# First projection by blocks of 128 features, with modulation weights loaded in that order and their row sums formed by TensorE

### What is the reference?

```python
mod_lat = jnp.split((jax.nn.silu(c) @ ada_w[i] + ada_b[i])[:, None, :], MOD_CHUNKS, axis=-1)
h_lat = _modulate(x_lat, norm1_g[i], mod_lat[0], mod_lat[1])
    # _rmsnorm(x, gain) * (1 + scale) + shift; shift = chunk 0, scale = chunk 1
y_lat = _sgu_mixer(h_lat, sgu_w_in[j], ...)
    # z = _gelu(h @ w_in); u, v = z[..., :2048], z[..., 2048:]
```

### Which lines change?

- The host lays out the first 16 `ada` tiles anew: tiles 2j and 2j+1 hold chunks 0 and 1 for the 128 features of block j, all 1024 rows. The first eight tiles of `w_v` are laid out so that tile j holds the 128 rows of block j and 1024 columns.
- `XT` is loaded first, then two `ada` tiles and one `w_v` tile for each block.
- `front_sums(j)`: TensorE itself multiplies the `ada` tiles by silu(c), 16 matmuls with one moving column for each block. `front_modulation(j)` on VectorE adds the bias and makes the gain of that block.
- `front_block(j)`: 24 matmuls add block j to eight output tiles in four banks, two tiles in a bank; ScalarE empties the banks after block 7, two tiles at a time.
- VectorE's 16 multiply-and-adds of `ada_f` are gone; the `wL` of the first eight tiles is made by VectorE whole, without GpSimd.
- The 20 following `ada` tiles are spread anew: 8 in `w_v` (loaded at tiles 12 to 15, two each; 12 before) and 12 in `w_u` (8 before).
- The dummy products of the front become one batch of 32, ahead of the norm.

```diff
+            sp.dma_start(XT[:, :, :], xt_d).then_inc(s_x, 16)
+            def load_front(j):
+                for m in (2 * j, 2 * j + 1):
+                    sp.dma_start(ada_f[FRONT_AT[m]][:, :], ada_d[m]).then_inc(s_front[m], 16)
+            for j in range(4):
+                load_front(j)
+                load(stream_dram["w_v", 0], 0, 0, j, first=True)
+            load_front(4)
+            load_front(5)
+            load(stream_dram["w_v", 0], 0, 1, 0)
...
-            for t in range(16):
-                if t >= RAW:
-                    load(stream_dram["w_v", 0], 0, t // 4, t % 4)
-                if t in ADA_W_V:
+            for t in range(8, 16):
+                load(stream_dram["w_v", 0], 0, t // 4, t % 4)
+                if t > 11:
                     load_ada(ada_s, m)
-                    m += 1
+                    load_ada(ada_s, m + 1)
+                    m += 2
...
@@ ScalarE @@
+            split_high(0, 0, 0)
+            root(0)
+            for j in range(KT):
+                split_high(0, (j + 1) // 4, (j + 1) % 4)
+                act.wait_ge(s_xn, j + 1)
+                nc.scalar.activation(hH[:, j, :], sq[:, j, :], ACT.Identity, bias=modcol(0, 0, j, 1)).then_inc(s_hH, 1)
...
@@ VectorE @@
-            for m in range(KT + 3):
-                ada_front(m)
-            modulations(1, (1,), O[3], (0,))
...
+            for j in range(KT):
+                front_modulation(j)
+                if j == 0:
+                    dve.wait_ge(s_rstd, 1)
+                scaled(0, j)
...
+                    low_front(j + 1)
+                low_h(0, j)
...
@@ TensorE @@
+            def front_sums(j):
+                if j > 1:
+                    pe.wait_ge(s_xn, j - 1)
+                bank = O[3 * (1 - j % 2)]
...
+                for c in range(2):
+                    for k in range(KT):
+                        at, m = (2 * (k % 4) + c) * P, 2 * j + k // 4
+                        ins = mm(bank[:, 2 * j + c:2 * j + c + 1], ada_f[FRONT_AT[m]][:, at:at + P], csT[:, k:k + 1],
+                                 start=(k == 0), stop=(k == KT - 1))
...
+            def front_block(j):
+                def place(t):
+                    return ring[t // 2][:, t % 2 * T:t % 2 * T + T]
+                def high(t):
+                    mm(place(t), wH[j % RAW][:, t * P:t * P + P], hH[:, j, :], start=(j == 0 and t % 2 == 0), stop=False)
+                    mm(place(t), wL[j % RAW][:, t * P:t * P + P], hH[:, j, :], start=False, stop=False)
+                def low(t):
+                    return mm(place(t), wH[j % RAW][:, t * P:t * P + P], hL[:, j, :], start=False,
+                              stop=(j == KT - 1 and t % 2 == 1))
...
             pe.wait_ge(s_const, 6)
-            pe.wait_ge(s_acc, 4)
-            keep_clock(12)
-            modulations(acc_f, 0, 1, KT, O[3])
+            keep_clock(32)
             for j in range(KT):
                 mean(0, j)
-            keep_clock(6)
-            pe.wait_ge(s_acc, ADA_FRONT - 3)
-            keep_clock(5)
+            pe.wait_ge(s_silu, 1)
+            front_sums(0)
             spread(0)
-            keep_clock(2)
-            modulations(acc_f, 1, 2, ADA_FRONT, O[3][:, KT:])
-            keep_clock(4)
+            pe.wait_ge(s_bank_a, 4)
+            for j in range(KT):
+                if j < KT - 1:
+                    front_sums(j + 1)
+                front_block(j)
...
-                    first_tiles(W_V, 0, s_bank_a, 0, 2)
-                    for t in (2, 3):
-                        pe.wait_ge(s_bank_a, t + 1)
-                        tile_product(W_V, 0, t, ring[t], hH, hL)
-                    stage("w_v", 0, s_bank_a, 0, lo=4)
+                    for t in range(8, 12):
+                        pe.wait_ge(s_bank_a, 4 + 2 * (t - 7))
+                        tile_product(W_V, 2, t - 8, ring[t - 8], hH, hL)
+                    stage("w_v", 0, s_bank_a, 0, lo=12)
```

More of the change, by code:

```diff
@@ L195, in build @@
         s_silu = sem("s_silu")
+        s_modf = sem("s_modf")
+        s_ft = sem("s_ft")
         s_ada = [sem(f"s_ada{x}") for x in range(4)]
@@ L218, in build @@
         s_rstd = sem("s_rstd")
-        s_first_l = sem("s_first_l")
-        s_first_r = sem("s_first_r")
         s_xn = sem("s_xn")
@@ L278, in build @@
         ADA_SLOTS = tuple(s for s in range(12) if s % 3 < 2)
-        ADA_W_V = tuple(t for t in range(16) if t % 4 < 3)
+        FRONT_AT = (8, 9, 10, 11, 0, 1, 2, 3, 4, 5, 6, 7, 12, 13, 14, 15)
         ADA_W_OUT = (4, 5, 7, 8)
@@ L314, in _ @@
                 sp.dma_start(dst, src).then_inc(s_first, 16)
[L315 to L320, removed]
+            sp.dma_start(XT[:, :, :], xt_d).then_inc(s_x, 16)
[8 more added lines that the diff above has]
+            load(stream_dram["w_v", 0], 0, 1, 0)
+            load_front(6)
+            load(stream_dram["w_v", 0], 0, 1, 1)
+            load_front(7)
+            load(stream_dram["w_v", 0], 0, 1, 2)
+            load(stream_dram["w_v", 0], 0, 1, 3)
             for dst, src in small_loads:
@@ L323, in _ @@
             m = ADA_FRONT
-            for t in range(16):
-                if t >= RAW:
-                    load(stream_dram["w_v", 0], 0, t // 4, t % 4)
-                if t in ADA_W_V:
+            for t in range(8, 16):
+                load(stream_dram["w_v", 0], 0, t // 4, t % 4)
+                if t > 11:
                     load_ada(ada_s, m)
-                    m += 1
+                    load_ada(ada_s, m + 1)
+                    m += 2
             for t in range(16):
                 load(stream_dram["w_u", 0], W_U, t // 4, t % 4)
-                if t < 8:
+                if t < 12:
                     load_ada(ada_s, m)
@@ L393, in low_second @@
                                         ALU.subtract).then_inc(s_l1, n)
[L395 to L399, removed]
             pool.wait_ge(s_acc, ADA_FRONT)
@@ L410, in _ @@
                 if layer == 0:
[L411 to L415, removed]
+                    low_second(0, 2, 0, 9)
+                    for s in range(1, 4):
+                        low_second(0, 2, s)
+                with pool.Fori(3 * (1 - layer), (end - base) // 4) as i:
                     for s in range(4):
@@ L450, in norm @@
                 root(n)
[L451 to L454, removed]
                 if n < NORMS - 1:
@@ L478, in _ @@
             act.wait_ge(s_const, 6)
-            norm(0)
+            split_high(0, 0, 0)
[4 more added lines that the diff above has]
+                nc.scalar.activation(hH[:, j, :], sq[:, j, :], ACT.Identity, bias=modcol(0, 0, j, 1)).then_inc(s_hH, 1)
             for layer in range(LAYERS):
@@ L483, in _ @@
                     warm()
-                    with act.Fori(0, 16 // 4) as i:
+                    for q in range(4):
+                        if q < 3:
+                            act.wait_ge(s_ft, q + 1)
+                        else:
+                            act.wait_ge(s_pe, KT)
+                        nc.scalar.activation(UV[:, SGU_FT + 2 * q:SGU_FT + 2 * q + 2, :].rearrange("p a t -> p (a t)"),
+                                             ring[q][:, :], ACT.Gelu).then_inc(s_bank_a, 2)
+                        if q < 2:
+                            split_high(0, 2, q + 1)
+                    with act.Fori(2, 16 // 4) as i:
                         for s in range(4):
@@ L680, in low_first, with low_front @@
                                         wH[s % RAW][:, 0:HALF].bitcast(fp32), ALU.subtract).then_inc(s_l0, n)
[L682 to L686, removed]
+            def low_front(j):
+                dve.wait_ge(s_h, j + 1)
+                nc.vector.tensor_tensor(wL[j % RAW][:, :], raw[j % RAW][:, :], wH[j % RAW][:, :].bitcast(fp32),
+                                        ALU.subtract).then_inc(s_l0, 1)
             def low_tile(base, i, s):
@@ L707, in add_ada @@
                     nc.vector.scalar_tensor_tensor(a, tile[:, :], w, a, ALU.mult, ALU.add).then_inc(s_acc, 1)
-            def ada_front(m):
-                dve.wait_ge(s_front[m], 16)
-                add_ada(acc_f, m // KT, ada_f[m], m, m % KT)
             def ada_tile(place, sums, x, m):
@@ L804, in _, with front_modulation, columns @@
             dve.wait_ge(s_silu, 1)
-            for m in range(KT + 3):
-                ada_front(m)
-            modulations(1, (1,), O[3], (0,))
[L808 to L811, removed]
-            dve.wait_ge(s_x, 16)
[L813 to L823, removed]
+            def front_modulation(j):
+                def columns(of):
+                    return of[:, 0:2 * KT].rearrange("p (c j) -> p j c", c=2)[:, j, :]
+                dve.wait_ge(s_modf, j + 1)
+                bank = O[3 * (1 - j % 2)]
+                after(step(nc.vector.tensor_tensor(columns(mod), bank[:, 2 * j:2 * j + 2], columns(adab), ALU.add)))
+                after(step(nc.vector.scalar_tensor_tensor(gs[:, 0, j:j + 1], modcol(0, 1, j, 1), 1.0, n1[:, j:j + 1],
```

(64 more changed lines are left out.)

### What does the profiler show before the change?

The page is one execution under the profiler, slowest core; times in us unless marked ns, Lnnn a source line. Parts: engine busy times, 40 slices in busy tenths (PEclk is TensorE's granted clock), DMA queues, the critical chain, the costliest instruction groups (busy, mean ns, idle before and its releaser), DMA issues.

```text
span 1924.4 us, 38569 instructions
## 1 busy us (share of the span) xinstructions
PE 1891.0 (98%) x13356; PEld 1694.0 (88%) x13356; DVE 1527.0 (79%) x2601; ACT 924.4 (48%) x1484; POOL 407.0 (21%) x205
## 2 busy tenths in 40 slices
PE   6999999999999999999999999999999999999998
PEld 6999999998888888888889899999888878888887
DVE  6876599957998888888886569994898888886555
ACT  3464444545555544444445444454555544444444
POOL 1544468820000000000003358870000000000000
PEclk8999999999999999999999999999999999999999
DMA  8855445555544445478883345455554454545553
GB/s 320 323 200 204 137 166 181 178 184 208 208 174 168 172 173 174 174 269 320 323 299 121 110 165 175 175 185 188 206 209 166 171 174 172 172 173 191 190 194 131
DMA packets 104182, 376.43 MB, mean 196 GB/s; under 512 B 12464, under 2 KB 12464, under 8 KB 103856
## 3 DMA queue, kind: packets, MB, share of 16 engines
q1 hardware_dynamic: 103680, 373.43, 54.6%
q0 software_dynamic: 432, 2.10, 0.3%
HBM read 374.43 MB, written 1.05 MB: 195 GB/s over the span
## 4 chain that ended last, share of the span: by engine, by line
PE 55%; issue 18%; POOL 15%; DMA 4%; DVE 4%; ACT 2%; SPq 1%; POOLq 0%; DVEq 0%; ACTq 0%
PE O L1530 12%; PE O L1532 12%; PE O L1531 12%; POOL wL L405 9%; PE ring L1496 7%; POOL wL L392 6%; PE ring L1498 4%; DMA raw<-in_u 3%; PE ring L1240 2%; PE ring L1241 2%; PE ring L1242 2%; ACT wH L434 2%; DVE wL L691 2%; PE ring L1472 2%; PE O L1472 1%
## 5 line engine op out<-in xcount | busy, mean ns | idle before, releaser
L434 ACT ACTIVATE wH<-raw 128x1024 fp32r<-128x1024 f32 x608 | 645.0, 1061 | 915.5 <-DMA raw<-in_v 376.8
L691 DVE TENSOR_TENSOR wL<-raw,wH 128x1024 fp32r<-128x1024 f32 x416 | 509.4, 1225 | 238.1 <-ACT wH L434 232.2
L1240 PE MATMUL ring<-hX,wH 128*128 128x256 f32 x1512 | 433.0, 286 | 5.3 <-DVE wL L679 3.8
L1241 PE MATMUL ring<-hX,wH 128*128 128x256 f32 x1512 | 427.6, 283 | 0.0
L1242 PE MATMUL ring<-hX,wL 128*128 128x256 f32 x1512 | 427.6, 283 | 0.0
L1530 PE MATMUL O<-wH,gateH 128*128 128x512 f32 x1024 | 406.5, 397 | 0.8 <-DVE gateL L1122 0.4
L1532 PE MATMUL O<-wH,gateL 128*128 128x512 f32 x1024 | 400.0, 391 | 0.0
L1531 PE MATMUL O<-wL,gateH 128*128 128x512 f32 x1024 | 398.8, 389 | 0.0
L1496 PE MATMUL ring<-hX,wH 128*128 128x512 f32 x1024 | 367.5, 401 | 0.0
L1240 PEld LDWEIGHTS ring<-hX,wH 128*128 128x128 f32 x1512 | 289.8, 192 | 7.6 <-POOL wL L405 2.7
L1241 PEld LDWEIGHTS ring<-hX,wH 128*128 128x128 f32 x1512 | 290.0, 192 | 0.1
(11 more groups left out here) (177 smaller groups left out, 2167.7 us busy)
## 6 DMA issues: line engine op xcount, KB each, us to landing
raw<-in_u SPq DMA_DIRECT2D x256, 512.0 KB, 3.4
raw<-in_v SPq DMA_DIRECT2D x256, 512.0 KB, 3.5
ada_v<-in_ada SPq DMA_DIRECT2D x40, 512.0 KB, 4.9
raw<-in_w_in SPq DMA_DIRECT2D x32, 512.0 KB, 4.4
raw<-in_w_q SPq DMA_DIRECT2D x32, 512.0 KB, 3.5
ada_s<-in_ada SPq DMA_DIRECT2D x20, 512.0 KB, 5.1
ada_f<-in_ada SPq DMA_DIRECT2D x16, 512.0 KB, 11.1
raw<-in_w_out SPq DMA_DIRECT2D x16, 512.0 KB, 3.5
```

Of the source, the lines that this page charges most:

```text
L434: nc.scalar.activation(wH[s % RAW][:, :], raw[s % RAW][:, :], ACT.Copy).then_inc(s_h, 1)
L691: nc.vector.tensor_tensor(wL[s % RAW][:, :], raw[s % RAW][:, :], wH[s % RAW][:, :].bitcast(fp32), ALU.subtract).then_inc(s_low, 1)
L1240: mm(bank[:, 0:T], a, xH[:, k0 + k, :], start=(first and k == 0), stop=False)
L1241: mm(bank[:, 0:T], a, xL[:, k0 + k, :], start=False, stop=False)
```

### How fast was the old version?

| | before |
|---|---|
| median of 3 runs | 1925.36 us (1922.24 to 1926.13) |
| profiled execution, its own time / span | 1926.24 us / 1924.4 us |
| PE busy | 1891.0 us (98%) |
| DVE busy | 1527.0 us (79%) |
| ACT busy | 924.4 us (48%) |
| POOL busy | 407.0 us (21%) |
| bytes moved | 376.43 MB, mean 196 GB/s |
| `ada_f` tiles: from issue to landing | 11.1 us (median of 16) |
| granted TensorE clock, mean | 0.992 |

### What did the forecast say?

TensorE, no longer transfers, was taken to bound the front: eight tiles at about 69 us against 64.3, 4.7 us later, plus 1 to 2 us of waits afterwards, about 6 us more: 1931.5 us, between 1923 and 1939.

### Faster or slower?

Change in run time: +1.6%.

The changed kernel takes **1956.07 us** (median of 4 runs, 1953.62 to 1958.6) against 1924.85 us for the kernel before in the same comparison: ratio **1.0162, 95% interval 1.0148 to 1.0175**, 31.2 us slower. The forecast was 1931.5 us, range 1923 to 1939.

The account below looks back on a forecast made before the run.

Parts of the forecast that it names:

- a stretch at half clock: In the front, as at 20 to 31 us before: would add 3 to 6 us, not included in the 1931.5 us.
- The start of the products: After dummies, means, sums of block 0, the spread and sums of block 1: first block product at about 24 us.
- The 64 instructions of the dummy products: At the start of the front: from 2 us, at 0.14 to 0.18 us each, ending near 12.5 us.
- the 32 of the norm's means: In the front after the dummy products: 32 instructions for the means take 3.6 us.
- the sums of blocks 0 and 1: On TensorE before the first block product: 3.7 us for each of the two blocks.
- The count of the sums: Per block on TensorE: 16 matmuls, 32 instructions, 3.7 us; eight blocks 29 us, more than their products' 22.8 us.
- sums and products of a block: In the front: TensorE needs 6.5 us for each block.
- the first eight output tiles: End of the front's blocks: done at about 69 us against 64.3 before, 4.7 us later.
- Transfers no longer limit in the front: Per block, 1.57 MB of transfers take 3.8 us, while TensorE needs 6.5 us.
- Waits behind the blocks: Paired modulation tiles at tiles 12 to 15 and four more for VectorE in the next stage: 1 to 2 us.

### Why the kernel became 31 us slower, and where the prediction failed

**Main cause: the column sums moved to TensorE hold its granted clock down, and the products pay.** The sums are 128 float32 matmuls (256 instructions) with one moving column. From 20 to 88 us TensorE was busy all the time, at a mean granted clock of 0.66 (between 1.2 and 2.4 GHz), against 0.91 before; the 24 products of a block took 4.4 to 5.3 us in seven of the eight blocks, where full clock makes it 2.85 us. With the same 256 instructions moving 128 equal columns, and nothing else changed but where the results are read, the clock was 1.00 there and the kernel took 1937.03 us: 19.0 of the 31.2 us were gone although each instruction did more. A lack of breaks is not the cause: with 128 columns TensorE was busy for all of the 44 us from 20 to 64 us, at 1.00.

**The step that failed** is the price of the clock: the prediction named a stretch at half clock as an aside worth 3 to 6 us, left it out of the forecast, and added up all sums and products at the full-clock rate. By the run with 128 columns it was worth 19.0 us. The trace of the kernel before had the warning: it ran at 0.50 from about 19 to 32 us, with TensorE fully busy, on one-column means and then on dummy products. The fall came after 1 us of idle time and 16 one-column instructions, so that trace left open which of the two had brought it down.

The Trainium skill ("TensorE: Matmul & The Clock Gate", Part 1) says that the clock gate is set by how busy TensorE has been recently. Busy in the sense of the profile was not enough here: 68.00 of 68 us at 0.66.

**The start of the products: direction right, 3.6 us off.** Forecast at about 24 us, measured at 27.6 us (35.7 before). The 64 instructions of the dummy products were quicker than forecast (8.9 us, done at 10.9), the 32 of the norm's means took 3.6 us as forecast; the sums of blocks 0 and 1 took 5.9 and 6.8 instead of 3.7 us each, mostly at half clock. With 128 columns the first product came at 23.6 us, which is no clean hit either: the dummies were earlier than forecast, and the first sums slower (5.5 us).

**The count of the sums: right.** The forecast of 32 instructions and 3.7 us for the sums of one block, more than its 2.85 us of products, held at full clock (3.9 us for the sums that ran nearly all at 1.00). With 128 columns sums and products of a block took 6.43 us together, against 6.5 forecast, and the first eight output tiles, forecast for 69 us, were done at about 68 us; in the changed kernel at about 89.5 us.

**Transfers no longer limit in the front: right.** Their queues were busy 0.39 of the time from 20 to 88 us, 0.86 before; with 128 columns, at full clock, 0.59 from 20 to 64 us.

**Waits behind the blocks: right mechanism, too small.** Forecast 1 to 2 us for the modulation tiles that come in pairs and for VectorE's additional ones in the next stage. From the ninth to the sixteenth output tile the kernel took 26.7 us against 20.5 before, 6.2 us more. The next modulation tile was issued only at 92.9 us, after 60 us of mostly idle transfer queues, and VectorE waited 7.0 us for it; TensorE was idle for 3.9 us between 88 and 122 us. Loading these tiles one each, the first at 68.1 us, shortened the stretch to 22.9 us, for a kernel time (1954.23 us) not clearly different; it spreads the loads and starts them earlier at once, so how much belongs to the pairs and how much to the late start is not shown. Loading and summing them under the blocks, in the 128-column version, shortened the stretch from 26.8 to 21.3 us, and the medians went from 1937.03 to 1931.88 us (intervals of the ratio to the kernel before 1.0036 to 1.0068 and 1.0029 to 1.0056, overlapping, so the size is not settled).

**The remainder.** With the clock and the late loads both repaired (128 columns, and the modulation tiles loaded and summed under the blocks), the kernel was still 7.5 us slower than the one before (1931.88 against 1924.37 us). In its trace the first eight tiles were done at 70.5 us against about 64.3 before, although the products began 9.7 us earlier: six rows of sums of 3.7 us each stand between the blocks of products, on the limiting engine, and no clock gives their time back. With three quarters of the sums left out, the kernel took 1919.59 us, 36.5 us less than the changed one and 5.7 us less than the one before. The next stage, the 16 tiles of `w_u`, was also longer, 56.8 us from its first to its last emptied bank against 51.9 before, and 54.8 us in both 128-column versions. The changed kernel puts four more modulation tiles there; that was not tried alone. The old kernel's lead over the changed one was 35.3 us at the end of that stage and 31.0 us at the end of the profiled executions; where the 4 us came back was not followed.

### What carries over to other kernels?

Before moving a matrix-vector product from an engine with time to spare to TensorE, count its instructions (two for each float32 matmul here) and ask what it does to the clock of the products around it: sums with one moving column cost 0.11 us an instruction at full clock, and nearly doubled the time of most products behind them (0.21 us apart in place of 0.12). If such sums must run there, look at the granted clock beside the busy share, and try more columns; do not count on interleaving to hide them. When a front stops being bound by transfers, start the next transfers inside it, or part of the gain can be lost right behind it.

### What did the runs show of the hardware?

- A fully busy TensorE can stay at half clock. With two one-column instructions between the products of 256 columns the granted clock, once down, stayed at 0.50 from 31 to 101 us without an idle gap. With 128 columns in the sum instructions, in rows between the products, it was 1.00 from 20 to 64 us, without a gap either.
- More columns can be faster: 1, 64 and 128 equal columns in the same 256 instructions gave a clock of 0.66, 0.89 and 1.00 from 20 to 88 us and 1956.07, 1944.47 and 1937.03 us.
- Order matters, and not as expected: the same sums in rows of 32 instructions, between rows of 24 products, let the clock return to 1.00 once a block (1956.07 us); woven between the products they did not (1975.26 us). With 8 one-column instructions a block in place of 32 it was 1.00 from 24 us on.
